# Three products of 256 columns in place of one of 512 and one of 256 in the feed-forward units of a decoder trunk

### What does this kernel compute?

```python
def swiglu(x, w_gate, w_up, w_down):
    return (jax.nn.silu(x @ w_gate) * (x @ w_up)) @ w_down

def reference(x, norm_g, final_g, ffn_w_gate, ffn_w_up, ffn_w_down, w_qkv, w_o, ...):
    for i in range(DEPTH):                       # 4 layers, x is 256 tokens x 1024, float32
        x = x + 0.5 * swiglu(rms_norm(x, norm_g[i, 0]), ffn_w_gate[i, 0], ffn_w_up[i, 0], ffn_w_down[i, 0])
        ...                                      # attention: q, k, v = split(rms_norm(x) @ w_qkv[i]); x = x + mix @ w_o[i]
        x = x + 0.5 * swiglu(rms_norm(x, norm_g[i, 2]), ffn_w_gate[i, 1], ffn_w_up[i, 1], ffn_w_down[i, 1])
    return rms_norm(x, final_g)
```

### Which lines change?

In the units with standing weights the `hi` part of the weights met a moving operand of 512 columns, the `hi` and the `lo` part of the tokens side by side; the third product, of the `lo` weights, went into the left half of the bank. ScalarE then copied the right half out, and VectorE added the left half to it. Now all three products have 256 columns and go into the left half; Silu and the multiplication read the bank directly. The waits of TensorE for a free bank are on the results of these two.

```diff
@@ ScalarE, own_step_of
                     act.wait_ge(top_used, plain + 1)
-                    nc.scalar.activation(gate_rest, own_bank(0)[:, :, T:2 * T], ACT.Copy).then_inc(gate_rest_ready, 1)
+                    nc.scalar.activation(gate_sb, own_bank(0)[:, :, 0:T], ACT.Silu).then_inc(own_silu_ready, 1)
                     split_to(g + (3 if after else 4))
-                    act.wait_ge(gate_ready, own_u + 1)
-                    nc.scalar.activation(gate_sb, gate_sb, ACT.Silu).then_inc(own_silu_ready, 1)
...
-                    act.wait_ge(gu_psum, plain * TB + 2)
-                    nc.scalar.activation(up_rest, own_bank(1)[:, :, T:2 * T], ACT.Copy).then_inc(up_rest_ready, 1)
@@ VectorE, own_step_of
-                    dve.wait_ge(gate_rest_ready, own_u + 1)
-                    nc.vector.tensor_tensor(gate_sb, own_bank(0)[:, :, 0:T], gate_rest, ALU.add).then_inc(gate_ready, 1)
...
-                    dve.wait_ge(up_rest_ready, own_u + 1)
-                    nc.vector.tensor_tensor(up_sb, own_bank(1)[:, :, 0:T], up_rest, ALU.add).then_inc(up_ready, 1)
...
                     dve.wait_ge(own_silu_ready, own_u + 1)
-                    dve.wait_ge(up_ready, own_u + 1)
-                    nc.vector.tensor_tensor(up_sb, up_sb, gate_sb, ALU.mult).then_inc(own_h_ready, 1)
+                    dve.wait_ge(gu_psum, (f * len(PLAIN) + PLAIN.index(s)) * TB + 2)
+                    nc.vector.tensor_tensor(up_sb, own_bank(1)[:, :, 0:T], gate_sb, ALU.mult).then_inc(own_h_ready, 1)
@@ TensorE, own_gate_up
-                        bank, cols = work[:, 2 * pair + t, :], slice(t * P, (t + 1) * P)
+                        bank, cols = work[:, 2 * pair + t, 0:T], slice(t * P, (t + 1) * P)
                         for k in range(DT):
                             hi, lo = proj(w_hi, c)[:, k, cols], proj(w_lo, c)[:, k, cols]
-                            if k:
-                                nc.tensor.matmul(bank[:, 0:T], lo, xn_hi[:, k, :], start=False, stop=False,
-                                                 skip_group_check=True)
-                            ins = nc.tensor.matmul(bank, hi, xn[:, k].rearrange("p h t -> p (h t)"), start=k == 0, stop=k == DT - 1,
-                                                   skip_group_check=True)
-                            if k == 0:
-                                nc.tensor.matmul(bank[:, 0:T], lo, xn_hi[:, k, :], start=False, stop=False,
-                                                 skip_group_check=True)
+                            nc.tensor.matmul(bank, hi, xn_hi[:, k, :], start=k == 0, stop=False)
+                            nc.tensor.matmul(bank, hi, xn_lo[:, k, :], start=False, stop=False)
+                            ins = nc.tensor.matmul(bank, lo, xn_hi[:, k, :], start=False, stop=k == DT - 1)
@@ TensorE, pair_step and own_step_of: waits for a free bank
-                    pe.wait_ge(gate_ready, own_u + 1)
+                    pe.wait_ge(own_silu_ready, own_u + 1)
                     quarter(0, block_of(0, 0), q, True, False)
-                    pe.wait_ge(up_ready, own_u + 1)
+                    pe.wait_ge(own_h_ready, own_u + 1)
...
-                        pe.wait_ge(gate_ready, own_u)
+                        pe.wait_ge(own_silu_ready, own_u)
...
-                        pe.wait_ge(up_ready, own_u)
+                        pe.wait_ge(own_h_ready, own_u)
```

More of the change, by code:

```diff
@@ L249, in trunk @@
         normed_ready, xn_hi_ready, xn_ready = sem("normed_ready"), sem("xn_hi_ready"), sem("xn_ready")
-        gate_rest_ready, gate_ready, own_silu_ready = sem("gate_rest_ready"), sem("gate_ready"), sem("own_silu_ready")
-        up_rest_ready, up_ready, own_h_ready = sem("up_rest_ready"), sem("up_ready"), sem("own_h_ready")
+        own_silu_ready, own_h_ready = sem("own_silu_ready"), sem("own_h_ready")
         silu_ready, h_ready, h_psum = sem("silu_ready"), sem("h_ready"), sem("h_psum")
```

### What did one profiled run look like?

The page is one execution under the profiler, slowest core; times in us unless marked ns, Lnnn a source line. Parts: engine busy times, 40 slices in busy tenths (PEclk is TensorE's granted clock), DMA queues, the critical chain, the costliest instruction groups (busy, mean ns, idle before and its releaser), DMA issues.

```text
span 1915.5 us, 23779 instructions
## 1 busy us (share of the span) xinstructions
PE 1899.7 (99%) x9980; PEld 1630.5 (85%) x9980; DVE 1513.8 (79%) x1411; ACT 1055.5 (55%) x1107; POOL 41.1 (2%) x34
## 2 busy tenths in 40 slices
PE   8999999999999999999999999999999999999998
PEld 7888998888888898888888889988888888988887
DVE  7978567978898788897788875779788987658986
ACT  5655555546555545665555553456556555556553
POOL 0000000000000000100000000000000000000000
PEclk9999999999999999999999999999999999999999
DMA  7555444455544552544554443444555444535443
GB/s 256 217 198 202 172 158 150 181 202 211 184 190 156 218 193 102 211 162 190 220 214 160 189 183 118 173 169 180 198 207 203 165 178 192 202 128 193 181 162 124
DMA packets 49899, 349.17 MB, mean 182 GB/s; under 512 B 6145, under 2 KB 6401, under 8 KB 7937
## 3 DMA queue, kind: packets, MB, share of 16 engines
q1 hardware_dynamic: 49360, 346.54, 48.2%
q10 hardware_dynamic: 432, 1.11, 0.2%
HBM read 346.58 MB, written 1.05 MB: 181 GB/s over the span
## 4 chain that ended last, share of the span: by engine, by line
PE 97%; DVE 2%; ACT 0%; DMA 0%; issue 0%; POOLq 0%; POOL 0%; DVEq 0%; ACTq 0%
PE work L1424 16%; PE work L1293 13%; PE work L1295 13%; PE work L1294 13%; PE acc L1293 10%; PE acc L1295 10%; PE acc L1294 10%; PE work L1422 7%; PE acc L1337 1%; PE work L1427 1%; PE work L1470 1%; PE work L1663 1%; DVE w_lo L758 0%; PE work L1632 0%; DMA x<-x_dram 0%; PE work L1532 0%
## 5 line engine op out<-in xcount | busy, mean ns | idle before, releaser
L758 DVE TENSOR_TENSOR w_lo<-raw,w_hi 128x2048 fp32r<-128x2048 f32 x311 | 708.4, 2287 | 75.3 <-ACT w_hi L464 72.6
L464 ACT ACTIVATE w_hi<-raw 128x2048 fp32r<-128x2048 f32 x311 | 587.0, 1909 | 93.0 <-DMA raw<-stream_dram 92.8
L1424 PE MATMUL work<-xn,w_hi 128*128 128x512 f32 x1280 | 450.9, 397 | 0.0
L1293 PE MATMUL acc<-w_hi,m_hi 128*128 128x512 f32 x824 | 325.3, 395 | 0.0
L1295 PE MATMUL acc<-w_hi,m_lo 128*128 128x512 f32 x824 | 321.6, 390 | 0.0
L1294 PE MATMUL acc<-w_lo,m_hi 128*128 128x512 f32 x824 | 321.4, 390 | 0.0
L1422 PE MATMUL work<-xn,w_lo 128*128 128x256 f32 x1120 | 315.4, 282 | 0.0
L1424 PEld LDWEIGHTS work<-xn,w_hi 128*128 128x128 f32 x1280 | 234.6, 188 | 44.3
L1422 PEld LDWEIGHTS work<-xn,w_lo 128*128 128x128 f32 x1120 | 211.5, 189 | 7.0
L1295 PEld LDWEIGHTS acc<-w_hi,m_lo 128*128 128x128 f32 x824 | 154.8, 188 | 32.8
L1294 PEld LDWEIGHTS acc<-w_lo,m_hi 128*128 128x128 f32 x824 | 155.0, 188 | 31.4
(11 more groups left out here) (223 smaller groups left out, 2687.3 us busy)
## 6 DMA issues: line engine op xcount, KB each, us to landing
raw<-stream_dram SPq DMA_DIRECT2D x311, 1024.0 KB, 4.8
extra<-stream_dram SPq DMA_DIRECT2D x16, 1024.0 KB, 7.8
x<-x_dram SPq DMA_DIRECT2D x2, 512.0 KB, 7.9
raw<-stream_dram ACTq DMA_DIRECT2D x2, 512.0 KB, 7.5
cst<-consts_dram SPq DMA_DIRECT2D x1, 832.0 KB, 6.8
out_dram<-x SPq DMA_DIRECT2D x3, 256.0 KB, 2.4
final_gain<-final_gain_dram SPq DMA_DIRECT2D x1, 512.0 KB, 7.3
out_dram<-wide SPq DMA_DIRECT2D x1, 256.0 KB, 2.8
```

Of the source, the lines that this page charges most:

```text
L464: nc.scalar.activation(w_hi[:, c % RING, :], raw_at(place), ACT.Copy).then_inc(hi_ready, 1)
L758: nc.vector.tensor_tensor(w_lo[:, c % RING, :], raw_at(place), w_hi[:, c % RING, :].bitcast(F32), ALU.subtract).then_inc(lo_ready, 1)
L1293: nc.tensor.matmul(dst, a_hi, b_hi, start=start, stop=False, skip_group_check=skip)
L1424: ins = nc.tensor.matmul(bank, hi, xn[:, k].rearrange("p h t -> p (h t)"), start=k == 0, stop=k == DT - 1, skip_group_check=True)
```

### What were the times without the change?

| what | before |
|---|---|
| time, median of 3 runs | 1917.72 us (1917.46 to 1918.55) |
| time of the profiled execution | 1917.28 us |
| its span | 1915.5 us |
| TensorE matmul busy (PE) | 1899.7 us, 9980 matmuls, 9980 weight loads |
| VectorE busy (DVE) | 1513.8 us, 1411 instructions |
| ScalarE busy (ACT) | 1055.5 us, 1107 instructions |
| granted TensorE clock | 0.996 of full speed |

### Faster or slower?

Change in run time: +0.67%.

| what | before | after |
|---|---|---|
| time, median | 1918.05 us (1917.46 to 1918.55, 4 runs) | 1931.25 us (1928.70 to 1931.94, 4 runs) |
| ratio after / before | | 1.0067, 95% interval 1.0054 to 1.0079 |
| span of the profiled execution | 1915.5 us | 1930.1 us |
| granted TensorE clock | 0.996 | 0.995 |

The kernel became 0.67% slower, 13.2 us between the medians, with the clock at its upper level, 2.4 GHz, in both.

What follows compares the result with a forecast made beforehand. The prediction took TensorE as the bound, busy 1899.7 of 1915.5 us. 10 to 13 us more for the added matmuls, 0 to 2 us back: 1917.7 plus 12, about 1930 us, with 1922 to 1933 in 8 cases of 10.

Steps and rivals of the forecast that it cites:

- TensorE's own stream sets the time, and no wait in it will vanish: Whole kernel: TensorE is busy 1899.7 of 1915.5 us; vanishing copies and additions count only if TensorE waited for them.
- A step takes 0.350 us before and will take 0.360 after: Contraction steps of the changed units: 0.008 to 0.010 us more per step, times 1280 makes 10 to 13 us more.
- The second reading of the old pace, 0.352: Old step in the changed units: the group's busy time, 450.9 us over 1280 steps, gives 0.352 us.
- the 10 us at the lower end of the prediction's sum: Changed units: low end of the 10 to 13 us added, from a difference of 0.008 us per step.
- The copies and additions are off the path and give back 0 to 2 us: 40 units each lose two ScalarE copies and two VectorE additions; with TensorE idle only 16 us, 0 to 2 us return.
- The size of what vanishes from VectorE: VectorE in 40 units: two additions fewer each, 0.69 us apiece, some 55 us of work off the path.
- The later release of up's banks will make nobody wait: Up's banks: the multiplication may release them 3 us later, but a quarter product of other banks precedes the next writer.
- The way to the other side: Changed units: alternating widths make the 0.350; three narrow products cost 0.340 us a step, kernel near 1905 us; faster 0.08.

### Why was the prediction right?

The prediction was a slowdown of about 12 us, to 1930 us; the kernel went from 1918.05 to 1931.25 us. The main cause is that each of 1280 contraction steps had two products (512 and 256 columns) and now has three of 256, each with its own weight load, for the same 768 columns: a step went from 0.350 to 0.360 us. With only the 512-wide product split in two, and every copy and addition left in place, the kernel took 1930.41 us; with only the copies and additions taken out, and the wide product left, 1917.78 us.

- *TensorE's own stream sets the time, and no wait in it will vanish.* Held. TensorE's idle time was 15.8 us and stayed at 16.0; its busy time grew by 14.4 us, the span by 14.6.
- *A step takes 0.350 us before and will take 0.360 after, the pace of attention's projections, where three products of 256 columns in the same order were 0.120 us each.* Held: the 32 steps of a unit took 11.18 us before and 11.51 after, 0.349 and 0.360 each. The price of the new form could be read from the same trace, since another part of the kernel already had it. The second reading of the old pace, 0.352, from the busy time of the group over its number, should not have been set against 0.360. It is close to the mean over all 1280 steps, which was 0.352 before and 0.362 after (451.2 and 463.6 us from start to start), as short stretches of steps between other products take longer in both kernels; 0.360 is the pace in an unbroken stream. Like against like gives 0.010 us by both readings, 12.4 to 13 us in all, and the 10 us at the lower end of the prediction's sum came from mixing them.
- *The copies and additions are off the path and give back 0 to 2 us.* Held, at the lower end: taking them out alone moved the time by 0.06 us, with an interval of 0.1% (2 us) on either side. The size of what vanishes from VectorE was put too high, about 55 us by the length of the records, 0.69 us times 80; the busy time fell by 47.1, as neighbouring instructions of VectorE overlap by some 0.08 us in the records. Nothing hung on it.
- *The later release of up's banks will make nobody wait.* Held: in the unit looked at, the multiplication that releases them ends at 73.90 us and the next product into them starts at 79.94.
- *The way to the other side, three narrow products at 0.340 us a step, the pace per column of the wide ones.* Didn't come. What the 512-wide products need beside their columns (0.227 less 0.213 us) is about what the 256-wide ones need (0.120 less 0.107): it is paid per matmul, not per column.

Why a third matmul costs anything is what the prediction had not asked. Widths and distances from start to start at 2.4 GHz, the 128 columns from the kernel after with all three products of a step cut to that width:

| columns | distance, us | columns alone, us |
|---|---|---|
| 128 | 0.112 | 0.053 |
| 256, three in a step | 0.120 | 0.107 |
| 512 (down weights) | 0.227 | 0.213 |

Down to 256 columns a matmul with its load takes its columns and some 13 ns more. By that, the old step would be 0.347 us and the new one 0.360. The old one was 0.350: over all its steps the median distance behind a wide product was 0.233 us instead of 0.227, and behind a narrow one 0.117 instead of 0.120. So of the third matmul's 13 ns some 3 were already spent, and 10 ns a step, 13 us in all, remained. Where these 3 come from stays open. The alternation of widths alone doesn't explain them, as two wide products in a row, at the border of two groups, lay 0.232 us apart as well. Under 256 columns this no longer holds, as the weight loads keep a pace of their own of about 0.112 us: cutting the middle one of three narrow products to 128 columns saved 11.5 ns of the 53 that its columns take, while the same 128 columns cut from the 512-wide product made a step 58 ns shorter in an unbroken stretch (0.350 to 0.292 us) and 53 ns over all steps. At 256 columns the kernel after stands just above that pace, and this is why leaving out columns there gains so little: with half of the columns gone from all three products a step was 24 ns shorter.

It stays open which part of the 13 ns belongs to the matmul and which to its load, since every matmul in these runs has a load. The Trainium skill, TensorE: Matmul & The Clock Gate, section Back-to-back issue gap, gives the distance of isolated matmuls as columns over 2.4 GHz plus 2.5 ns, and says that in a real stream the load counts too. By 2.5 ns for each of 1280 matmuls the change would cost an estimated 3 us; the 13.2 us measured disagree with that figure. They fit the sentence on streams, though no run here separates the load from the matmul.

### What carries over to other kernels?

Where TensorE is the bound, count matmuls as well as columns: here one wide product with an addition elsewhere beat two narrow ones into the same sum, by 13.2 us. That can hold only as long as the engine that adds has time to spare. Look for the new shape elsewhere in the same trace before a change, and take its distance from start to start; the length of a record or the busy time of a group says less. Compare like with like: the pace in an unbroken stream with another such pace, a mean over all with a mean over all. Work taken off an engine that nobody waited for, 46 us of VectorE and 41 of ScalarE, was worth nothing here.

### What did the runs show of the hardware?

- In an unbroken stream of 128-wide products, each with its weight load of 128 columns, one followed the other after 0.112 us, so they ran at less than half of their columns' pace (0.053 us).
- A single 128-wide product between 256-wide ones was over after 0.06 us, but its neighbour then took 0.17 instead of 0.12: the loss appears in the record of another line than the one that causes it.
- Loading the weights that already stand was neither dearer nor cheaper than loading others: with the order of the second and third product exchanged, the three groups had the same busy times (365.1, 362.2 and 362.4 us) and the kernel took 1932.09 us against 1931.25.
- With the 512-wide products cut to 384 columns, a wait of TensorE for VectorE of 19.5 us appeared that had not been there. The freedom of VectorE (79% busy in the kernel before) was an average: in the pair of units from 79 to 105 us it was busy for 24.9 of 26 us.
